# An encoder block on eight cores: tokens loaded in contiguous blocks, a new order of the first stage, first keys made early, and a ring of five score banks

## The edit

The host adds x once more, laid out so that a block of 512 tokens is contiguous in every partition, and stage 1 loads it in 16 pieces instead of 32. Turn times are new; the copy of the turned rotary keys goes from VectorE to ScalarE. Four pieces of 1024 keys of head 0 (`kpm`, `kp`), half of that head's keys, are made at the end of stage 1, from norms held in three further buffers. In the attention the scores lie in a ring of five banks and are issued bank by bank, one bank further ahead; a pair that lies across the ring's end has two exponentials of 512 columns. Only one bank is left for the outputs. The retention's key weights are loaded in one piece and scaled by VectorE rather than GpSimd, in pairs 8 to 15.

```diff
-    TURN1 = {'cast': -1.15, 'G': -0.55, 'c': 0.0, 'q': 0.1, 'diag': 0.25, 'rstd': 0.35, ...}
+    TURN1 = {'x': -3.55, 'G': -1.35, 'diag': -0.35, 'kpm': -0.1, 'c': -0.05, 'rstd': 0.15, ...}
...
+        if kind in ("kpm", "kp"):
+            return 15.2 + 0.7 * i + TURN1[kind]
...
-            p.dma_start(out=xgb[b % 4][:, k:k + 4, :], in_=xT[k * 128:(k + 4) * 128, b * TB:(b + 1) * TB].rearrange("(k p) c -> p k c", p=128)).then_inc(
-                *C.inc("xk%d" % (b % 4), ("x", n), 16))
+            if b == 2:
+                pool.wait_ge("xk0", ("x", 0))
+            p.dma_start(out=xgb[b % 4][:].rearrange("p k c -> p (k c)"), in_=xB[b * 128:(b + 1) * 128, :]).then_inc(*C.inc("xk%d" % (b % 4), ("x", b), 16))
...
+        store_rk(sp, 1)
+        sp.wait_ge("xk3", ("x", 15))
+        for mk in range(4):
+            sp_norms(sp, mk)
+        store_rk(sp, 2)
...
+            elif kind == "kpm":
+                pe.wait_ge("ckvn", 2 * t + 1)
+                pe.wait_ge("setup", "latw")
+                for x in range(2):
+                    pe.e.matmul(rp(*e)[:, x * 512:(x + 1) * 512], lhsT=wkv[:, 0:128], rhs=ckvn[:, (2 * t + x) * 512:(2 * t + x + 1) * 512],
+                                start=True, stop=True).then_inc(*C.inc("k_ps", 2 * t + x))
...
+        def key_turned(b):
+            act.wait_ge("tr_ps", b)
+            a.copy(out=KRS[96:128, b * TB:(b + 1) * TB], in_=rp("tr", b)[64:96, 512:1024]).then_inc(*C.inc("krsT", b))
...
-        def key_turned(b):
-            dve.wait_ge("tr_ps", b)
-            v.tensor_copy(out=KRS[96:128, b * TB:(b + 1) * TB], in_=rp("tr", b)[64:96, 512:1024]).then_inc(*C.inc("krsT", b))
...
+        def first_keys(m):
+            cs, rb = slice(m * 1024, m * 1024 + 1024), norms3(m)
+            dve.wait_ge(*landed3(m))
+            dve.wait_ge("krsT", 2 * m + 1)
+            v.tensor_tensor(out=Kh2[0][64:96, cs], in0=KRS[96:128, cs], in1=rb[96:128, :], op=ALU.mult)
+            for x in range(2):
+                dve.wait_ge("k_ps", 2 * m + x)
+                v.scalar_tensor_tensor(out=Kh2[0][0:64, (2 * m + x) * 512:(2 * m + x + 1) * 512], in0=rp("kpm", m)[0:64, x * 512:(x + 1) * 512],
+                                       scalar=gg[:, 0:1], in1=rb[0:64, x * 512:(x + 1) * 512], op0=ALU.mult, op1=ALU.mult).then_inc(*C.inc("kh", 2 * m + x))
...
-    order3 = [("k", 0, 0), ("s", 0), ("s", 1), ("v", 0, 0), ("k", 0, 1), ("v", 0, 1), ("k", 0, 2)]
+    order3 = [("s", 0, 0), ("s", 0, 1), ("s", 1, 0), ("s", 1, 1), ("v", 0, 0), ("s", 2, 0), ("v", 0, 1)]
     for n_ in range(1024):
         if n_ + 2 < 1024:
-            order3.append(("s", n_ + 2))
+            order3.append(("s", n_ + 2, 1))
+        if n_ + 3 < 1024:
+            order3.append(("s", n_ + 3, 0))
...
+        if n_ % 32 == 1 and n_ > 32:
+            order3.append(("p", n_ - 1))
+        if n_ % 32 or n_ == 0:
+            order3.append(("p", n_))
...
-    def outputs3(u):
-        return bank(4 + u % 2)
+    PO3 = bank(5)
+
+    def half3(n, i):
+        return bank((2 * n + i) % 5)
...
-                if n >= 2:
-                    pe.wait_ge("exp", n - 2)
+                if n >= 3 - i:
+                    pe.wait_ge("exp", n - 3 + i)
...
-                if kp == 0 and u >= 2:
-                    pe.wait_ge("o", u - 2)
+                if kp == 0 and u >= 1:
+                    pe.wait_ge("o", u - 1)
...
-            a.activation(out=pt4[n % 4][:], in_=ps4[n % 2], func=AF.Exp).then_inc(*C.inc("exp", n))
+            at = 2 * n % 5 * 512
+            if at == 2048:
+                a.activation(out=pt4[n % 4][:, 0:512], in_=half3(n, 0), func=AF.Exp)
+                a.activation(out=pt4[n % 4][:, 512:1024], in_=half3(n, 1), func=AF.Exp).then_inc(*C.inc("exp", n))
+            else:
+                a.activation(out=pt4[n % 4][:], in_=psum[:, at:at + 1024], func=AF.Exp).then_inc(*C.inc("exp", n))
...
+            elif e[0] == "W":
+                dve.wait_ge("xs0", ("w", 0))
+                v.tensor_scalar(out=wkg[:, e[1], :], in0=wkf[:, e[1], :], scalar1=gmix[:, e[1]:e[1] + 1], scalar2=None, op0=ALU.mult).then_inc(
+                    *C.inc("wkg", e[1]))
...
-        for k in range(8):
-            pool.wait_ge("xs%d" % (k % 2), ("w", k))
-            p.tensor_tensor(out=wkg[:, k, :], in0=kf3[k % 2][:].rearrange("p h c -> p (h c)"), in1=gmix[:, k:k + 1].broadcast_to([128, 512]),
-                            op=ALU.mult).then_inc(*C.inc("wkg", k))
...
+        m["xB"] = np.ascontiguousarray(x[b][order].reshape(16, TB, 8, 128).transpose(0, 3, 2, 1)).reshape(16 * 128, 8 * TB)
```

More of the change, by code:

```diff
@@ L119, in build_nc @@
     xR = din("xR", [NT, D])
+    xB = din("xB", [16 * 128, 8 * TB])
     postd = din("posT", [128, 64], I32)
@@ L208, in build_nc @@
     P1TOP = mem.top
+    mem.top = P3BASE
+    Kh2 = [sb("Kh%d" % i, [96, NT], BF16) for i in range(2)]
+    mem.top = BASE + 80 * 1024
+    rkb = [sb("rkb%d" % i, [128, 1024], F32) for i in range(2)]
+    mem.top = P1TOP + 4096
+    rkx = [sb("rkx%d" % i, [128, 1024], F32) for i in range(3)]
     mem.top = BASE + 24 * 1024
@@ L377, in build_nc @@
     rs2 = ss1
[L381 removed]
+    TURN1 = {'x': -3.55, 'G': -1.35, 'diag': -0.35, 'kpm': -0.1, 'c': -0.05, 'rstd': 0.15, 'cq': 0.35, 'q': 0.35, 'kp': 0.45, 'craw': 0.45, 'krope': 0.55, 'qrope': 0.65, 'cqraw': 0.7, 'sqq': 0.7, 'sqc': 0.75, 'ckt': 0.75, 'qsum': 0.75, 'sums': 0.8, 'qscale': 0.85, 'qroot': 0.85, 'cqsq': 0.95, 'roots': 1.1, 'tq': 1.4, 'tr': 1.45, 'ks': 1.75, 'ckvn': 1.85, 'krs': 1.95, 'qt': 1.95, 'cqT': 1.95, 'ksq': 2.0, 'cqf': 2.05, 'ksum': 2.4, 'kadd': 2.95, 'rkl': 3.8, 'rk': 3.8, 'rkT': 4.45}
     def when1(kind, i):
[L385 to L386 removed]
         if kind in ("ks", "ksq", "ksum"):
@@ L389, in when1 @@
         if kind in ("q", "sqq", "qsum", "qroot", "qscale", "qrope", "tq", "qt"):
-            return 1 * i + 3 + TURN1[kind]
+            return 1.0 * i + 3 + TURN1[kind]
         if kind in ("kadd", "rkl", "rk", "rkT"):
             return 4 * i + 3 + TURN1[kind]
+        if kind in ("kpm", "kp"):
+            return 15.2 + 0.7 * i + TURN1[kind]
         return i + TURN1[kind]
@@ L398, in steps1 @@
                                      key=lambda z: (z[0], z[1][1]))]
-    order1 = steps1({"G": 16, "c": 16, "cq": NOB, "tr": 16, "cqT": NOB, "ks": 32, "q": 16, "tq": 16, "rk": 4})
+    FIRSTK = 4
+    order1 = steps1({"G": 16, "c": 16, "cq": NOB, "tr": 16, "cqT": NOB, "ks": 32, "q": 16, "tq": 16, "rk": 4, "kpm": FIRSTK})
     ring1 = {e: r for r, e in enumerate(e for e in order1 if e[0] != "G")}
@@ L471, in q_rope, with columns @@
             p.tensor_tensor(out=qn[:, :, 80:96], in0=qa1[:, :, 16:32], in1=qb1[:, :, 16:32], op=ALU.add).then_inc(*C.inc("qrope", t))
-        def columns(n):
-            b, k = n // 2, 4 * (n % 2)
+        def columns(b):
+            if b == 2:
+                pool.wait_ge("xk0", ("x", 0))
             if b >= 4:
@@ L479, in columns @@
                     pool.wait_ge("c_ps", ("q", b - 4))
-            p.dma_start(out=xgb[b % 4][:, k:k + 4, :], in_=xT[k * 128:(k + 4) * 128, b * TB:(b + 1) * TB].rearrange("(k p) c -> p k c", p=128)).then_inc(
-                *C.inc("xk%d" % (b % 4), ("x", n), 16))
-        for kind, i in steps1({"x": 32, "krope": 16, "ckt": 16, "qrope": 16}):
+            p.dma_start(out=xgb[b % 4][:].rearrange("p k c -> p (k c)"), in_=xB[b * 128:(b + 1) * 128, :]).then_inc(*C.inc("xk%d" % (b % 4), ("x", b), 16))
+        for kind, i in steps1({"x": 16, "krope": 16, "ckt": 16, "qrope": 16}):
             {"x": columns, "krope": key_rope, "ckt": latents, "qrope": q_rope}[kind](i)
@@ L491, in sp_p1 @@
         store_rk(sp, 0)
[L492 to L495, removed]
+        store_rk(sp, 1)
[3 more added lines that the diff above has]
+        store_rk(sp, 2)
+        for mk in range(4, FIRSTK):
+            sp_norms(sp, mk)
+        store_rk(sp, 3)
     def store_rk(sp, g):
@@ L510, in free1 @@
             kind, t = inring1[ring1[e] - 3]
+            if kind == "kpm":
+                pe.wait_ge("kh", 2 * t + 1)
+                return
             if kind == "tr":
@@ L518, in tokens @@
         def tokens(b):
-            pe.wait_ge("xk%d" % (b % 4), ("x", 2 * b + 1))
+            pe.wait_ge("xk%d" % (b % 4), ("x", b))
         def columns(b, out, n0, w):
@@ L659, in key_roots @@
             root(ks1[:, g, :, :], 96.0, "rstd_ln", ("k", g)).then_inc(*C.inc("rk", g))
-        steps = {"rstd": rstd_block, "sqc": latent_squares, "cqsq": query_latent_squares, "roots": latent_roots, "ckvn": latents_turned,
+        steps = {"rstd": rstd_block, "sqc": latent_squares, "cqsq": query_latent_squares, "roots": latent_roots, "ckvn": latents_turned, "krs": key_turned,
                  "cqf": query_latents_turned, "ksq": k_square, "sqq": q_square, "qroot": q_root, "qt": q_turned, "rkl": key_roots}
-        times = {"rstd": 16, "sqc": 16, "cqsq": NOB, "roots": 16, "ckvn": 16, "cqf": NOB, "ksq": 32, "sqq": 16, "qroot": 16, "qt": 16, "rkl": 4}
```

(106 more changed lines are left out.)

2 lines of the change are left out of this document (removed).

## The program it belongs to

```python
c_q, c_kv, k_rope, q_r, k_r, v_r, g_r, gate_logits = split(rms_norm(x, g_mix) @ w_in)
# latent attention: 8 heads, 64 + 32 query/key columns, 64 value columns
q  = (rms_norm(c_q, g_q_a) @ w_q_b).reshape(B, S, 8, 96)
kv = (rms_norm(c_kv, g_kv_a) @ w_kv_b).reshape(B, S, 8, 128)
k  = concatenate([kv[..., :64], broadcast(k_rope)], -1);  v = kv[..., 64:]
q, k = rms_norm(q, g_qn), rms_norm(k, g_kn)          # then rope on the last 32 columns
o_a = softmax(q @ k.T * 96 ** -0.5) @ v              # all 8192 keys
y_a = o_a @ w_mla_out
# bidirectional retention on rope(q_r), rope(k_r), v_r, in chunks of 128
y_b = (silu(g_r) * _rms(ret)) @ w_ret_out
x = x + (gates[..., :D] * y_a + gates[..., D:] * y_b) @ w_out
gate, up = split(rms_norm(x, g_ffn) @ w_gate_up)
x = x + (silu(gate) * up) @ w_down                   # D = 1024, hidden 2816
```

## Baseline

| what | us |
|---|---|
| time before, median of 3 (lowest, highest) | 2356.43 (2277.78, 2418.87) |
| the profiled execution | 2275.43 |
| its span (slowest core, core 3; the cores 2261.8 to 2273.9) | 2273.9 |
| busy over the span: TensorE matmul, ScalarE, VectorE, GpSimd | 2101.2, 1365.6, 922.2, 689.3 |
| 100 to 140 us, busy of 40: TensorE, VectorE, ScalarE, GpSimd | 32.51, 36.48, 29.93, 35.57 |
| 200 to 300 us, busy of 100: TensorE, ScalarE | 76.02, 66.75 |
| 300 to 600 us, busy of 300: TensorE, ScalarE | 299.27, 296.88 |

### Profiler output for the unedited kernel

One profiled execution on the slowest core, in us unless ns is written; L12 is line 12 of the kernel. 1 busy time (PEld: TensorE's weight loads), 2 busy tenths in 40 slices (PEclk: granted clock), 3 DMA queues, 4 the chain that ended last, 5 costly groups with the idle time before them and its releaser, 6 DMA issues.

```text
span 2273.9 us, 48392 instructions; the slowest of 8 cores (2261.8 to 2273.9 us)
## 1 busy us (share of the span) xinstructions
PE 2101.2 (92%) x18202; PEld 1139.1 (50%) x18202; DVE 922.2 (41%) x1385; ACT 1365.6 (60%) x1657; POOL 689.3 (30%) x833
## 2 busy tenths in 40 slices
PE   4885899999999999999998988879998799999999
PEld 4662455565556555555554444444443344444444
DVE  6895641424244222433034456643333522313224
ACT  3775799999999999999996345541122211010110
POOL 3784266101652015531001556760000010110110
PEclk9996899999999999999999999989999899999999
DMA  8783553434454354546227010123115232551536
GB/s 139 107 130 50 116 94 34 94 39 87 60 84 71 57 82 60 90 46 119 30 86 153 14 19 1 17 48 65 33 17 88 79 37 25 51 50 13 55 31 169
DMA packets 230850, 150.18 MB, mean 66 GB/s; under 512 B 174160, under 2 KB 205408, under 8 KB 229856
## 3 DMA queue, kind: packets, MB, share of 16 engines
q0 software_dynamic: 202064, 81.28, 31.8%
q1 hardware_dynamic: 28560, 65.80, 9.4%
HBM read 219.14 MB, written 8.66 MB: 100 GB/s over the span
## 4 chain that ended last, share of the span: by engine, by line
PE 64%; ACT 13%; DVE 7%; POOL 5%; issue 5%; DMA 4%; ACTq 0%; DVEq 0%; SPq 0%; POOLq 0%
PE psum L82 33%; PE psum L1018 15%; ACT pt L1042 11%; PE psum L1031 7%; PE psum L991 3%; PE psum L999 2%; POOL gS L1290 2%; DMA xs<-xT 1%; PE psum L976 1%; DMA rkb<-rkd 1%; POOL rr L1336 1%; DMA xgb<-xT 1%; POOL OBt L1341 1%; POOL Qr L1297 1%; DVE y L1599 1%
## 5 line engine op out<-in xcount | busy, mean ns | idle before, releaser
L1042 ACT ACTIVATE pt<-psum 128x1024 bf16<-128x1024 f32 x1024 | 983.6, 1022 | 35.8 <-PE psum L1018 27.2
L1031 PEld LDWEIGHTS psum<-Vp,pt 128*128 128x128 bf16 x8192 | 384.8, 97 | 242.4 <-issue 3.5
L1031 PE MATMUL psum<-Vp,pt 128*128 128x65 bf16 x8192 | 416.4, 193 | 0.7 <-ACT pt L1042 0.7
L1018 PE MATMUL psum<-QTodd,Kh 96*128 96x512 bf16 x1024 | 303.5, 377 | 10.4 <-ACT pt L1042 6.6
L1018 PE MATMUL psum<-OA,Kh 96*128 96x512 bf16 x1024 | 308.2, 382 | 2.4 <-DVE Kh L1062 1.3
L1858 ACT ACTIVATE f<-psum 128x512 f32<-128x512 f32 x88 | 52.5, 597 | 351.4 <-PE psum L82 351.4
L82 PE MATMUL psum<-x1n,wgu 128*128 128x512 bf16 x960 | 210.8, 382 | 0.0
L1062 DVE SCALAR_TENSOR_TENSOR Kh<-psum,gg,rkb 64x512 bf16<-64x512 f32 x128 | 95.1, 743 | 171.3 <-PE psum L976 170.8
L1871 DVE TENSOR_TENSOR actT<-psum,f 128x512 bf16<-128x512 f32 x88 | 60.9, 692 | 239.1 <-PE psum L82 239.1
L82 PE MATMUL psum<-actT,wdn 128*128 128x512 bf16 x704 | 152.4, 379 | 0.0
L82 PEld LDWEIGHTS psum<-x1n,wgu 128*128 128x128 bf16 x960 | 94.4, 98 | 115.0 <-issue 3.3
(11 more groups left out here) (250 smaller groups left out, 2926.6 us busy)
## 6 DMA issues: line engine op xcount, KB each, us to landing
rkb<-rkd SPq DMA_DIRECT2D x64, 512.0 KB, 4.0
xgb<-xT POOLq DMA_DIRECT2D x32, 512.0 KB, 10.0
xs<-xT SPq DMA_DIRECT2D x64, 256.0 KB, 2.8
xk<-xT POOLq DMA_DIRECT2D x48, 256.0 KB, 4.8
xw<-xR POOLq DMA_DIRECT2D x48, 256.0 KB, 5.2
yT<-f SPq DMA_DIRECT2D x32, 256.0 KB, 3.1
wgu<-wgu POOLq DMA_DIRECT2D x30, 256.0 KB, 5.7
wvp<-wvall POOLq DMA_DIRECT2D x10, 512.0 KB, 9.0
```

Of the source, the lines that this page charges most:

```text
L1018: m = pe.e.matmul(bank(n % 2 * 2 + i), lhsT=Kh2[h % 2][:, kt * 128:(kt + 1) * 128], rhs=QT(h)[0:96, qb * TB:(qb + 1) * TB], start=True, st ...
L1031: m = pe.e.matmul(outputs3(u)[:, j * 128:j * 128 + 65], lhsT=pt4[n % 4][:, i * 512 + j * 128:i * 512 + (j + 1) * 128], rhs=Vp[:, kt, h % 2 ...
L1042: a.activation(out=pt4[n % 4][:], in_=ps4[n % 2], func=AF.Exp).then_inc(*C.inc("exp", n))
```

## Expected

The prediction took ScalarE to set the attention's pace. Its terms, +22 - 20 - 7 - 11 + 3 = -13 us, and some 5 us less for a smoother start, took 2275 to 2257 us, range 2215 to 2335.

## On the chip

Faster: a run takes 1.0% less time than it did.

The kernel after takes 0.9897 of the time before, with a 95% interval of 0.988 to 0.9914: about 1% faster, some 23 us. It took 2251.08, 2252.40 and 2254.35 us, the kernel before 2272.51 and 2277.78 us; the medians of all runs (2253.38 us after, 2356.43 and later 2317.11 us before) also hold runs in which a die ran at a lower granted clock, so the ratio and not the medians tells the effect. The profiled execution is the one of 2251.08 us, with a span of 2249.5 us (core 2).

The account below looks back on a forecast made before the run.

Parts of the forecast that it names:

- The ring of score banks: Attention: five score banks have little to give as ScalarE sets the pace; split exponentials cost about +22 us.
- The price of a divided exponential: Attention, every fifth pair: two 512-column exponentials take 1070 ns instead of 960, 110 ns more for 205 pairs.
- The first stage: Stage 1: 7 us saved at the first block, 11 us by the pace, about 3 us lost to keys.
- the first block: Start of stage 1: contiguous blocks, and the third block held back until the first is there, may save 7 us.
- the pace: Stage 1: a 0.69 us copy per block moved to ScalarE, with the new order, gives 11 us in all.
- the keys: End of stage 1: making half of head 0's keys there costs about 3 us.
- The start of the attention: Half of head 0's keys and norms ready at the attention's start: 20 us taken back.
- a smoother start: Added after the sum of terms: some 5 us less.
- The single output bank: Attention outputs: neither gives nor takes in the sum.
- the forecast's case for a slower kernel: Output-bank waits of about 1 us at 31 unit changes, split exponentials, no first-stage gain: 2310 us; slower: 0.13.

## Afterwards

### Why the total came out near, and its terms did not

The prediction said 2257 us against 2275, and 2251 to 2254 were measured. That the total came near is luck: its terms were wrong in both directions.

**The ring of score banks was the step that failed.** It was put at +22 us, all of it cost: ScalarE was taken to set the pace, with 35.8 us idle in 1024 exponentials, so a fifth bank had little to win. With the ring alone the kernel took 0.9852 of the time before (0.9825 to 0.9879), about 34 us less. With the ring but without the extra bank of lead it took 1.0024 (1.0012 to 1.0036). So the lead is the main cause of the outcome: a score matmul can start one bank earlier.

What was misread is ScalarE's saturation. In the kernel before (medians of 700 pairs from pair 300 on, core 3), an exponential is recorded with 1023 ns; the score matmul two pairs on starts 144 ns after its end; the two score matmuls take 592 ns, and the exponential that they feed starts 152 ns later. These add to 1911 ns for two pairs, and 574 of the 700 distances over two pairs lay between 1900 and 1920 ns: 956 or 957 ns a pair. The mean is 969, as 55 of the 700 steps take 1.1 us or more. The loop was closed, and it, not ScalarE, set the pace. In 64% of these pairs (51 to 64% by core) the exponential started within 155 ns of the end of its scores, as one does that was waiting for them; after the change, in 27% (core 2). ScalarE can start one every 903 ns: that is what the kernel after shows where exponentials wait behind each other. The 957 ns looked like full occupancy because the records overlap: a record of 1023 ns shares 66 ns with the next one on average in the loop, and 103 where the starts are 920 ns apart. A wait shorter than that overlap leaves no idle time in the profile. The pace of 960 ns was in the prediction's own arithmetic and taken for ScalarE's; the other side of the loop, 107 us of idle time ahead of the score matmuls and their weight loads from 300 to 1200 us, most of it called "issue", was left out.

The overlap could have been questioned: the Trainium skill, "ScalarE: Activation LUTs", section "What ACT_TABLE_LOAD costs", states that back-to-back activations overlap by about 93 ns. The trace before shows 103 ns where the starts are closest and only 66 on average in the loop, which is how a hidden wait looks; with the fifth bank it is 193 ns (records of 1097 ns, median, starts 904 ns apart), so the measured overlap is no fixed figure. The Trainium skill, "Perfetto Trace Analysis", section "DVE / Act Engine Instruction", says why records overlap at all: they run from the start of execution to the acknowledged write, and the next instruction may begin before that. The trace agrees as far as it can: records of 1023 ns start 920 ns apart.

**The price of a divided exponential was mis-sized.** It was 110 ns; with the ring alone a divided pair takes 969 ns from start to start and an undivided one 925, so 44 ns for 205 pairs, 9 us instead of 22. Two halves start 477 ns apart, and the 597 ns of the prediction are again a record's duration.

**The first stage went the other way.** It was put at -15 us (7 for the first block, 11 for the pace, 3 back for the keys); the first exponential started 19 us later. The first block did land 8 us earlier, though its latents were scaled only 3 us earlier. But the latent weights, which VectorE needs next in its order, landed at 52.8 us instead of 44.6, beside the loads of three more blocks of 1 MB, issued at 18.8, 19.3 and 32.5 us. With those blocks held back the weights landed at 33.8 us, and the first exponential came 4 us sooner. The angles and decays now sit between the first blocks, and by the fifth block the stage was 18 us behind; at their old places they gave the early blocks 7 us back, but took 4 again behind the last block. With the blocks held back and the angles and decays at their old places the first exponential came 7.4 us sooner (222.8 us against 230.2), and the kernel took 0.9881 (0.9864 to 0.9898). Of the 12 us that remain, 3 are lost before the second block's latents and 4 from there to the fifth's, and their cause stays open. Some 4 lie behind the last block, where the early keys are made: with the decays and the early keys there, 40.5 us pass from the last block's latents to the first exponential, with the decays alone (the kernel before) 36.1. That is near the 3 us that the keys were put at, though no run separates them from the new order. The pace per block hardly moved (69.3 us against 70.0 for eight blocks), although VectorE lost a copy of 0.69 us to ScalarE in each, where it takes 0.58 us: its busy share had been read as a limit, and less work for it did not make the blocks faster.

That weights and blocks share the DMA engines is what the held blocks show. The Trainium skill, "DMA: Bandwidth & Descriptors", section "Queues, rings and completion order", states that an engine takes turns between its queues packet by packet; longer packets of one queue would then leave the other less. The blocks' packets are of 8 KB in the trace after and of 1 KB before, which fits 27.9 us against 12.9 us for the last piece of the weights, but no run here separates the packets' size from the amount that is in flight.

**The start of the attention was mis-sized.** 20 us were expected back from making half of head 0's keys early; from the first exponential to pair 28 the kernel needs 43.8 us instead of 45.6, and 43.6 with the ring alone and no early keys. The wait for norms of 13.4 us became one of 11.4 us at the fifth piece. So the early keys brought no measurable time there. The further 5 us for a smoother start had no row behind them, and no run shows them.

**The single output bank** was put at nothing, and in the forecast's case for a slower kernel at 1 us for each of 31 unit changes. With the whole change the steps at the unit changes are 922 to 947 ns on average, with a mean of 933 ns over all pairs (core 2); nothing of that size shows.

The main cause, in one line: one bank of lead opened the closed loop, and the mean distance of the exponentials fell from 969 to 933 ns, 35 us over the steady part and 34 us in the kernel's time; the new first stage gave some 10 of these back (0.9852 with the ring alone, 0.9897 with everything).

### What to carry to other kernels

An engine that shows no idle time may still be waiting, when its records overlap: compare its start-to-start time with the shortest one that it reaches, and add up the loop that runs through the buffers it shares with its partner. If the loop's sum divided by the pairs in flight equals the pace, one more buffer can be worth more than it costs, even an uneven one: here 34 us net of 9 for the divided pairs. When loads are made larger or sooner, look at what small load the next engine needs first, and what work a new order puts between the first blocks.

### What the runs showed of the hardware

An exponential of 128x1024 from PSUM is recorded with 1023 ns where it waited for its scores and with up to 1171 ns where it stood behind another one; the pace is then 903 ns, so the longer records come with the faster pace. The exponentials before and after (least, median and greatest duration in ns):

```profile
L1042 ACT ACTIVATE pt<-psum x1024: 1019/1023/1027, 212.5 to 1227.7; 128x1024 bf16<-128x1024 f32 x171
L1104 ACT ACTIVATE pt<-psum x819: 1018/1096/1171, 232.4 to 1206.1; 128x1024 bf16<-128x1024 f32 x164
```

Halves of 512 columns are recorded with 592 to 732 ns and start 477 ns apart. From 20 to 60 us the granted clock was 0.83 after the change, with TensorE busy 23.85 of 40 us, and 0.96 before it, with 29.38 of 40. A load of 1.25 MB in three pieces had its last piece (768 KB) under way for 27.9 us beside loads of 1 MB, and for 10.8 us without them.
